# Two rings of PSUM banks in a projection phase, and the rotation three items behind its product

### Which function is being tuned?

```python
h = adaln(rms_norm(x, g_mix), sh1, sc1)
proj = h @ w_in
q_a, k_a, v_a, q_b, k_b, v_b, gate_a, gate_b = jnp.split(proj, IN_OFFSETS, axis=-1)
q_a = rope(rms_norm(q_a.reshape(B, S, SWA_Q_HEADS, HEAD_DIM), qn_swa), positions)
k_a = rope(rms_norm(k_a.reshape(B, S, SWA_KV_HEADS, HEAD_DIM), kn_swa), positions)
q_b = rope(rms_norm(q_b.reshape(B, S, MOBA_HEADS, HEAD_DIM), qn_moba), positions)
k_b = rope(rms_norm(k_b.reshape(B, S, MOBA_HEADS, HEAD_DIM), kn_moba), positions)
# attention, output projection, MLP ...
```

### What was edited?

Banks are now drawn from named rings. In the projection phase the products of the items take banks 0 to 3 in turn, and everything else (head-norm product, rotation, value tiles, norm sum, conditioning) takes banks 4 to 7 in turn. QR is issued for item i-3 instead of i-2. GpSimd's squares wait in addition for the norm sum before them, which reads the same tiles. After the phase the rings are as they were.

```diff
-        self.ring = list(range(8))
-        self.at = 0
+        self.rings = {'all': list(range(8))}
+        self.at = {}
+
+    def use(self, **rings):
+        self.rings = rings
+        self.at = {}
...
-    def one(self):
-        b = self.ring[self.at % len(self.ring)]
-        self.at += 1
-        return self._turn(b, [b])
+    def one(self, which='all'):
+        ring = self.rings[which if which in self.rings else 'all']
+        at = self.at.get(id(ring), 0)
+        self.at[id(ring)] = at + 1
+        return self._turn(ring[at % len(ring)], [ring[at % len(ring)]])
...
     def norm_sum(l, w, s):
         st = add('NM', l=l, w=w, s=s, t=pb.one())
         norms[l, w, s] = st['n']
+        named['sums'] = st['t']
...
-        it = dict(l=l, s=s, what=what, p=p, i=len(items), t=pb.one(), norm=norms[l, 1, s])
+        it = dict(l=l, s=s, what=what, p=p, i=len(items), t=pb.one('items'), norm=norms[l, 1, s])
...
     def phase_a(l):
-        prev = [None, None]
+        pb.use(items=[0, 1, 2, 3], all=[4, 5, 6, 7])
+        prev = [None, None, None]
...
                 if prev[0] is not None:
                     item_scale(l, prev[0])
-                    if prev[1] is not None:
-                        rope(l, prev[1])
-                prev = [it, prev[0]]
+                if prev[2] is not None:
+                    rope(l, prev[2])
+                prev = [it, prev[0], prev[1]]
...
+        rope(l, prev[2])
         item_scale(l, prev[0])
         rope(l, prev[1])
         rope(l, prev[0])
...
+                        if p['sums'] is not None:
+                            e.wait_ge(ps_full[p['sums'].key], p['sums'].n)
                         e.tensor_tensor(out=sq_of(p['l'], p['w'], p['s'], p['j']), in0=x_of(p['s'], p['j']),
```

More of the change, by code:

```diff
@@ L111, in norm_sum @@
         norms[l, w, s] = st['n']
+        named['sums'] = st['t']
     def norm_square(l, w, s, j):
-        add('NS', l=l, w=w, s=s, j=j, x=named.get(('x', l, w, s)), old=named.get(('keys', l)) if w == 2 else None)
+        add('NS', l=l, w=w, s=s, j=j, x=named.get(('x', l, w, s)), sums=named.get('sums'), old=named.get(('keys', l)) if w == 2 else None)
     def norm_apply(l, w, s, j):
@@ L326, in order @@
             add('WL', l=l, what=w, it=last)
-        pb.ring = [6, 7]
+        pb.use(all=[6, 7])
         late = chain(*[values(l, s, tq) for s in (2, 3) for tq in range(4)])
@@ L334, in order @@
         attention(l, 3, chain(out_proj(l, 1), mix(l, 2)), 64)
-        pb.ring = list(range(8))
+        pb.use(all=list(range(8)))
         def between(gen, extra):
```

### What does the profiler show before the change?

One profiled execution on the slowest core, in us unless ns is written; L12 is line 12 of the kernel. 1 busy time (PEld: TensorE's weight loads), 2 busy tenths in 40 slices (PEclk: granted clock), 3 DMA queues, 4 the chain that ended last, 5 costly groups with the idle time before them and its releaser, 6 DMA issues.

```text
span 2726.0 us, 34300 instructions; the slowest of 8 cores (2713.7 to 2726.1 us)
## 1 busy us (share of the span) xinstructions
PE 2200.0 (81%) x11134; PEld 864.9 (32%) x11348; DVE 1147.1 (42%) x1900; ACT 1078.0 (40%) x1552; POOL 254.9 (9%) x279
## 2 busy tenths in 40 slices
PE   0455577879799959999997666787978999999999
PEld 0122222222122424444443222222222234444444
DVE  4254663242322534444455567334232145444444
ACT  2233455545466531111133455554545664111111
POOL 2122320000000110000011333000000011000000
PEclk9778888989799979999999888898978999999999
DMA  9611235000000471625231000420000018030202
GB/s 191 145 31 24 39 53 87 4 29 1 31 1 20 87 126 32 101 39 93 54 94 62 8 8 3 84 39 31 1 32 1 1 35 151 1 62 10 53 20 105
DMA packets 21195, 135.66 MB, mean 50 GB/s; under 512 B 2976, under 2 KB 3104, under 8 KB 11296
## 3 DMA queue, kind: packets, MB, share of 16 engines
q0 software_dynamic: 15408, 85.14, 18.9%
q1 hardware_dynamic: 5616, 48.32, 4.8%
HBM read 199.70 MB, written 18.87 MB: 80 GB/s over the span
## 4 chain that ended last, share of the span: by engine, by line
PE 67%; ACT 11%; DVE 10%; issue 8%; DMA 3%; DVEq 0%; ACTq 0%; SPq 0%; POOL 0%; another core or an unknown queue 0%; POOLq 0%
PE PS L787 16%; PE PS L778 15%; PE PS L749 8%; PE PS L736 4%; PE PS L658 4%; PE PS L768 4%; PE PS L758 3%; DMA SB<-w_ada 3%; PE PS L739 3%; PE PS L717 2%; ACT SB L857 2%; PE PS L714 2%; PE PS L683 2%; ACT SB L840 1%; ACT SB L842 1%
## 5 line engine op out<-in xcount | busy, mean ns | idle before, releaser
L857 ACT ACTIVATE SB<-PS 128x1024 bf16<-128x1024 f32 (+3 forms) x382 | 347.3, 914 | 302.7 <-PE PS L717 253.5
L778 PE MATMUL PS<-SB 128*128 128x512 bf16 x1998 | 447.9, 380 | 3.1 <-issue 0.2
L787 PE MATMUL PS<-SB 128*128 128x512 bf16 x2010 | 444.9, 379 | 2.0
L880 ACT ACTIVATE SB<-PS 128x512 f32<-128x512 f32 x256 | 152.4, 597 | 659.0 <-PE PS L778 656.5
L658 PE MATMUL PS<-SB 128*128 128x512 bf16 x811 | 235.9, 439 | 128.0 <-DVE SB L950 65.3
L1060 DVE SCALAR_TENSOR_TENSOR SB<-PS,SB 128x512 bf16<-128x512 f32 x256 | 176.3, 691 | 281.7 <-ACT SB L880 281.6
L1065 DVE SCALAR_TENSOR_TENSOR SB<-PS,SB 128x512 f32<-128x512 f32 x256 | 192.1, 751 | 218.8 <-PE PS L787 218.8
L787 PEld LDWEIGHTS PS<-SB 128*128 128x128 bf16 x2048 | 200.5, 98 | 241.5
L778 PEld LDWEIGHTS PS<-SB 128*128 128x128 bf16 x2048 | 198.7, 98 | 237.3 <-issue 1.9
L749 PE MATMUL PS<-SB 128*128 128x512 bf16 x988 | 264.7, 396 | 8.3 <-issue 4.0
L736 PE MATMUL PS<-SB 128*64 128x512 bf16 (+3 forms) x764 | 156.5, 405 | 137.4 <-DVE SB L1028 74.2
(11 more groups left out here) (102 smaller groups left out, 2120.1 us busy)
## 6 DMA issues: line engine op xcount, KB each, us to landing
SB<-w_ada POOLq DMA_DIRECT2D x48, 512.0 KB, 5.2
SB<-x SPq DMA_DIRECT2D x8, 2048.0 KB, 15.1
SB<-w_up POOLq DMA_DIRECT2D x16, 1024.0 KB, 16.5
SB<-w_dn POOLq DMA_DIRECT2D x16, 1024.0 KB, 26.3
SB<-w_g POOLq DMA_DIRECT2D x8, 1024.0 KB, 18.5
xsp<-SB SPq DMA_DIRECT2D x4, 2048.0 KB, 7.7
SB<-xsp SPq DMA_DIRECT2D x4, 2048.0 KB, 7.9
out<-SB SPq DMA_DIRECT2D x3, 2048.0 KB, 6.4
```

The lines of the kernel that those rows point to most:

```text
L778: ins = e.matmul(bank(t), b16(mlp_at('up', g, f // 4) + (q * 512 + (f % 4) * 128) * 2, 128), h2_of(p['s'], q), start=q == 0, stop=q == 7)
L787: ins = e.matmul(bank(t), b16(mlp_at('dn', g, j // 4) + (f * 512 + (j % 4) * 128) * 2, 128), u_of(p['q'], f), start=f == 0, stop=f == 7)
L857: e.activation(out=to, in_=of, func=AF.Exp, scale=SCALE).then_inc(ps_free[t.key], 1)
L880: e.activation(out=msq[i % 2], in_=bank(t), func=AF.Square).then_inc(mlp_squared, 1)
```

### How fast was the old version?

| | |
|---|---|
| median, lowest and highest of 3 runs | 2730.38, 2727.95, 3023.1 us |
| the profiled execution: time, span in the profile | 2728.46 us, 2726.0 us |
| granted clock, mean of each core | 0.915 to 0.926 |
| TensorE busy (matmuls) | 2200.0 us, 81% |
| VectorE, ScalarE, GpSimd busy | 1147.1, 1078.0, 254.9 us |
| one VectorE operation of an item: L950, L962, L966 | 0.75, 0.68, 1.15 us |
| one product of an item at full clock (8 matmuls), by the timeline | 1.89 us |
| TensorE waiting for the next slice's norm (L658 for L830), layer 0 and layer 1 | 31.0 us, 20.8 us |

### Did it help?

The kernel now needs 3.3% less time.

The changed kernel takes 2640.34 us (median of 4 runs, lowest 2639.07). Against the kernel before the ratio is 0.9673, with a 95% interval of 0.9645 to 0.9701: 3.3% faster, some 89 us of 2730.

The account below looks back on a forecast made before the run. TensorE, issuing in order, was held by VectorE's L950: 136.6 us of waits, half given up to VectorE's pace (68 left), perhaps 18 taken back, about 50 gained, so 2680 us, range 2640 to 2716.

Parts of the forecast that it names:

- upside only: TensorE in the projection phase: with fewer waits it may hold a higher clock; no time was counted for it.
- the halving of the waits over all slices: Projection phase: half the L950 waits given up because VectorE sets the pace in slices 2 and 3, leaving 68 us.
- 136.6 us of waits for L950: TensorE's projection-phase idle time ended by VectorE's multiplication: 79.0 us in layer 0, 57.6 in layer 1; the change removes both forms.
- Taken back, perhaps 18 us: Slices 0 and 1: longer waits for the next norm and quickly returning short-lived banks cost perhaps 18 us, leaving about 50.
- the case for a slower kernel: Items with four short-lived tiles: TensorE waits each item, 52 losing half a microsecond, about 2756 us; slower by over 2%, 0.03.

### Why the gain was nearly twice the forecast

The direction and the mechanism of the waits were right; two terms of the sum were wrong. The forecast was 2680 us, a gain of 50 us, with 2640 us as the fast edge of its range. The change measured 0.9673 of the kernel before (0.9645 to 0.9701), 89 us, at or just past that edge. The step that failed most is the clock, which the forecast put at nothing ("upside only") and which measured 20.9 us in the products of slices 0 and 1. Next comes the halving of the waits over all slices: 87.2 us stood in the slices where they could go, where the forecast kept 68.

**The main cause.** In slices 0 and 1 most turns (8 of 13) draw four PSUM tiles (product, value, head norm, rotation), so eight shared banks come round every two turns, and a product takes over the bank of the item two before, which L950 had not yet read. The head-norm chain of that item (0.70 us logarithm, 0.64 us exponential, 0.76 us multiplication, with gaps) then stood bare between two products: 2.3 to 2.6 us of idle TensorE in a turn. With the two rings alone, and the rotation left two items behind, the kernel took 0.971 of the time before (0.9691 to 0.9729); with the rotation moved alone it took 1.0005 (0.9985 to 1.0026); with products confined to two banks and the rotation three behind it took 2887.62 us, the slowest of all. So the bank decides. The rotation's distance adds 10 to 13 us (the intervals of the two ratios overlap, so this is less firm), and only when the rings have freed the product: with the rings alone, 31.0 us of waits in slices 0 and 1 stood before the rotation.

**136.6 us of waits for L950, of which half was given up because VectorE sets the pace in slices 2 and 3.** The waits were read rightly but not by slice, and the windows began after the first turns. Over the whole phases they are 147.8 us: 87.2 in slices 0 and 1 (50.0 and 37.2) and 60.6 in slices 2 and 3. The part to give up was 60.6, not half; the part that could go was 87.2, where the forecast worked with 68. The reason behind the step held for the turns of slices 2 and 3 that have only items to do: there VectorE runs without a pause, and its multiplication L950 starts every 2.6 us both before and after.

```profile
1682.82 0.74 DVE L950 SCALAR_TENSOR_TENSOR SB<-PS,SB 128x512 bf16<-128x512 f32 x1
1683.47 0.68 DVE L962 TENSOR_TENSOR SB<-PS,SB 128x512 f32<-128x512 f32 x1
1684.32 1.14 DVE L966 TENSOR_TENSOR SB<-SB 128x512 bf16<-128x512 f32 x1 [0.17 <-DVE SB L962]
1685.43 0.75 DVE L950 SCALAR_TENSOR_TENSOR SB<-PS,SB 128x512 bf16<-128x512 f32 x1
```

That is VectorE in slice 3 of layer 1 before the change; after it, the same line starts at 1603.50 and 1606.08 us, 2.58 us apart.

The forecast overlooked a second limit. Over slices 2 and 3 VectorE is busy for only 95.3 of 140 us in layer 0 and 94.6 of 133 us in layer 1. While the next slice's norm is scaled (L944, two scalings a turn), VectorE idles in each turn, because ScalarE's shift of the scaled tile, square, logarithm and exponential come one after the other before L950. Layer 1 before the change:

```profile
1573.14 1.40 DVE L944 SCALAR_TENSOR_TENSOR SB<-SB 128x512 f32<-128x512 f32 x2
...
1577.30 0.75 DVE L950 SCALAR_TENSOR_TENSOR SB<-PS,SB 128x512 bf16<-128x512 f32 x1 [2.75 <-ACT SB L842]
...
1579.89 1.40 DVE L944 SCALAR_TENSOR_TENSOR SB<-SB 128x512 f32<-128x512 f32 x2
```

Such a turn took 6.75 us before, and after the change (scalings at 1495.59 and 1502.33 us) it took 6.74 us, with a pause of 2.76 us in it: neither the banks nor the rotation's place reach this chain. In slices 2 and 3 the waits of TensorE other than those for the next norm are about 64 us after the change, under other names, and the two slices of both layers gave 3.6 us together.

**Taken back, perhaps 18 us, by longer waits for the next norm and by the short-lived banks.** Between the items of slices 0 and 1, 22.1 us of waits remain or are new (17.0 in layer 0, 5.1 in layer 1), and waits for the norm and for the conditioning weights grew by 3.7 us. That is 25.8 us, somewhat more than forecast. The short-lived banks, which were feared here and in the case for a slower kernel, are not shown to have a part in it: with a fifth such bank, and three for the products, the kernel took 0.9657 (0.9634 to 0.968) of the time before, the same as the change. That a tile waits for VectorE's backlog whichever bank it has fits this, but is not isolated, since the products lost a bank and waited 37.8 us for L950 again.

**"A denser TensorE may hold its clock higher, which I count as upside only."** This is the largest term that was missing. The timeline of the kernel before already showed it: after a wait of 2.45 us the next eight matmuls took 3.56 us, at 1.2 GHz, where they take 1.89 us at 2.4 GHz. In slices 0 and 1 the same matmuls kept TensorE busy 14.3 us (layer 0) and 11.6 us (layer 1) less after the change, 25.9 us together. Of these 20.9 us are products at a higher clock; about 5 us are ends of matmul records that no longer stand bare before a wait (0.17 us at each of 29 waits, an estimate). Put right, the sum over slices 0 and 1 is 87.2 - 22.1 - 3.7 + 25.9 = 87.3 us, against 88.4 us read from the first product of the phase to the norm sum of slice 1 (173.2 us before and 129.4 after in layer 0, 118.8 and 74.2 in layer 1). Read on VectorE, at its first scaling of the next norm, the two slices gave 80.7 us, and the whole phases 84.3; TensorE now issues that norm sum further ahead of VectorE, so some 8 of the 88.4 us return within the phase.

That the clock follows the waits, and is not an accident of the two traces, was tried by itself. The kernel before, with nothing changed but 160 idle matmuls in its waits, took 0.9971 of its time (0.996 to 0.9981): 8 us less (5 to 11 by the interval) for more work, and its products in slices 0 and 1 took 100.8 us instead of 115.8. A second sign: with products confined to two banks and waiting for L950 in nearly every item, the same 457 matmuls of slices 2 and 3 in layer 0 kept TensorE busy 117.8 us at a mean granted clock of 0.69, where the kernel before had 86.3 us at 0.84. So some 8 us of clock cost are shown in elapsed time; that all 20.9 us became elapsed time is worked out from the traces, not isolated. The Trainium skill, in "TensorE: Matmul & The Clock Gate", section "HAM oscillation — how this bites in real kernels", describes another kernel in which bursts of matmuls, divided by waits for DMA, each start again at half clock, and it prices the lost clock apart from the waits. The traces here agree with the 3.56 and 1.89 us above, though here the clock did not fall after every wait.

**The case for a slower kernel**, each short-lived bank wanted again after one item and TensorE stopped in each, did not occur. In layer 1 one wait of 5.1 us is left in the whole stretch of slices 0 and 1, behind VectorE's key means (2.55 and 2.62 us of work in one piece).

### What carries over to other kernels?

When short-lived and long-lived tiles share one ring of banks, what counts is how many turns of the loop pass before the longest-lived tile's bank is wanted again, in the turns that draw most tiles: here eight banks were two turns, and four banks of its own were four. Sort the waits by stage before halving them: the same wait could go where only the bank stood in the way, and was worth almost nothing (3.6 us) where VectorE, or the chain between ScalarE and VectorE, set the pace. And price a wait of TensorE with what its clock does after it: look at the matmuls behind the wait, and if they run at half clock, removing the wait can pay for them too.

### What did the runs show of the hardware that was not expected?

Idle gaps of 2.3 to 2.6 us, repeated in each turn, came with stretches at half clock (1.2 GHz): eight matmuls after a gap of 2.45 us took 3.56 us instead of 1.89, though not after every gap (after the one before it, 2.56 us, they took 1.89). In this stretch of layer 1 the granted clock was still 1.00 during the gap of 2.45 us and 0.52 from 1466 to 1468 us. Filling about 1.7 us of each gap with matmuls whose results are overwritten made the kernel 0.3% faster, with 160 matmuls more.
